# Key transposes over three PSUM banks, prompt value sums one unit later, value loads begun by SyncE

## The edit

Four edits.

1. A third bank. Key turns go to banks 0, 1, 7, 0, ... in a circle (`TP_BANK`); the turns of the heads and of the decode weights stay in banks 0 and 1. `transpose_unit` now waits for the copy of the last turn that used the same bank (`tp_before`). The six transposes of the prompt's keys ahead of the attention go over three banks too.
2. The step `probs` is cut in two. `probs` keeps the three transposes; the new step `sum` (`head_sum` on PE, `take` on DVE) does the wait for the copy, the three value matmuls and the taking out, and stands behind the next key or value unit. The next head's scores wait for the sums that stand before them in the list, which is one fewer.
3. SP issues the value units as well, behind the key units. The first output-projection weights (`wo`, 0) now follow the first value unit of group 1. POOL keeps only the stores, the 16 small ones now at its start.
4. The 32 page numbers of group 0 are read into registers of SP once, ahead of a layer's key units, and serve its key and its value units. Those of group 1 are still read unit by unit, for keys and for values.

```diff
 def attention_order():
...
             steps.append(("key", g, n) if phase < 2 else ("value", g, n))
+            if turned is not None:
+                steps.append(("sum", turned))
+                turned = None
             for kind in ("probs", "score"):
-                steps += [(kind, h) for h, at in enumerate(HEAD_PLACES[kind]) if at == (phase, n)]
+                heads = [h for h, at in enumerate(HEAD_PLACES[kind]) if at == (phase, n)]
+                steps += [(kind, h) for h in heads]
+                if kind == "probs" and heads:
+                    turned = heads[0]
...
-    return steps
+    return steps + [("sum", turned)]
...
+        TP_BANK[_u] = (0, 1, 7)[(4 * _k + _x) % 3] if _step[0] == "key" else None
...
+        TP_BANK[_u] = next(b for b in (0, 1) if b != TP_BANK.get(_u - 1))
...
+                held = page_numbers(sp, range(PAGES * GSEQ))
                 for n in range(2 * NU):
...
-                        numbers = page_numbers(sp, range(first, first + PAGES // 2))
+                        numbers = page_numbers(sp, range(first, first + PAGES // 2)) if g else held[first:first + PAGES // 2]
...
-                sp.wait_ge(d_scored, SCORES * (L + 1))
-                load(names[L, "wo", 0])
+                for n in range(2 * NU, UNITS):
...
+                    if m:
+                        numbers = page_numbers(sp, [PAGES * (GSEQ + s) + c for s in range(GSEQ)]) if g else held[c::PAGES]
+                    position_free(sp, L, n)
...
+                    if n == 3 * NU:
+                        sp.wait_ge(d_scored, SCORES * (L + 1))
+                        load(names[L, "wo", 0])
...
                 sp.wait_ge(d_o, OUTS * (L + 1))
+                sp.wait_ge(pv_done, 2 * HEADS * (L + 1))
...
             def transpose_unit(u, parts, dst):
-                if u >= 2:
-                    pe.wait_ge(tp_free, u - 1)
-                for o, src in zip(dst(bank(u % 2)), parts):
+                if tp_before[u] is not None:
+                    pe.wait_ge(tp_free, tp_before[u] + 1)
+                for o, src in zip(dst(tp(u)), parts):
...
-                    bank6_free(n, before("probs", ("score", n)))
+                    bank6_free(n, before("sum", ("score", n)))
...
+                def head_sum(n):
+                    m, h = HEAD_ORDER[n]
+                    pe.wait_ge(tp_free, units + UNIT_AT["probs", n] + 1)
+                    bank6_free(before("score", ("sum", n)), n)
                     o = bank(6)[:, 384:512]
...
-                    elif step[0] == "probs":
+                    elif step[0] == "sum":
                         take(step[1])
```

60 lines of the change are left out of this document (36 added, 24 removed).

## The computation

```python
def stick_breaking(q, k, v, qpos, sb_bias):          # heads b, past keys in pages of 128 rows
    z = jnp.einsum('bqhd,bkhd->bhqk', q, k).astype(jnp.float32) * scale
    z = z + sb_bias.astype(jnp.float32)[None, :, None, None]
    valid = kpos[None, :] < qpos[:, None]
    log_beta = jax.nn.log_sigmoid(z)
    log_keep = jnp.where(valid, jax.nn.log_sigmoid(-z), 0.0)
    later = lax.cumsum(log_keep, axis=3, reverse=True) - log_keep
    a = jnp.where(valid, jnp.exp(log_beta + later), 0.0).astype(v.dtype)
    return jnp.einsum('bhqk,bkhd->bqhd', a, v)
...
for layer in range(DEPTH):                            # 2
    qa, ka, va, qb, kb, vb = project(xp, w_in[layer])
    oa = dilated_prompt(qa, ka, va, slopes)           # prompt: 8 heads a, softmax over 3 windows
    ob = stick_breaking_prompt(qb, kb, vb, sb_bias[layer])   # prompt: 8 heads b
...
    past_k = cache_sb_k[layer][page_table].reshape(DEC_BATCH, PAST_LEN, N_HEADS_B, HEAD_DIM)
    past_v = cache_sb_v[layer][page_table].reshape(DEC_BATCH, PAST_LEN, N_HEADS_B, HEAD_DIM)
    ob_s = stick_breaking(qb_s, k_all, v_all, q_pos_sample, sb_bias[layer])   # samples
    oa_s = dilated_mixture(qa_s, k_ext, v_ext, q_rows_sample, slopes)
```

## Baseline

| | |
|---|---|
| median of 3 runs | 2305.43 us (2305.3 to 2305.72) |
| the profiled execution, its own time | 2314.72 us |
| its span, first to last instruction | 2312.9 us |
| PE busy | 2054.7 us (89%) |
| ACT, DVE, POOL busy | 304.5, 677.1, 135.1 us |
| chain that ended last, by engine | PE 80%, DVE 7%, ACT 4%, DMA 4% |
| mean granted TensorE clock | 0.925 of full speed |
| attention of layer 0 | 134.7 to 363 us |
| attention of layer 1 | 844.6 to 1068 us |
| HBM read and written | 603.33 and 72.74 MB |

### Profiler output for the unedited kernel

How to read it: one execution, slowest core, us unless ns; L and a number is a source line. 1 busy time by engine, 2 the same in 40 slices (tenths; PEclk the granted TensorE clock), 3 DMA queues, 4 the chain that set the end, 5 groups by cost and what they waited for, 6 DMA issues and landing times.

```text
span 2312.9 us, 23828 instructions
## 1 busy us (share of the span) xinstructions
PE 2054.7 (89%) x9394; PEld 915.3 (40%) x9394; DVE 677.1 (29%) x1051; ACT 304.5 (13%) x661; POOL 135.1 (6%) x248
## 2 busy tenths in 40 slices
PE   8988788999999998877889998999998899988783
PEld 4445333677434445433423333233343233422231
DVE  0144623344103135433512212331212322232114
ACT  0045212100000025412100000000000000000000
POOL 0001520000000000440000000000000000000000
PEclk9999867999999999977789998999999899989997
DMA  9266875699959336787239988385777598999992
GB/s 328 93 187 215 258 238 200 240 376 358 367 202 307 127 125 214 261 254 249 93 147 367 350 331 333 146 303 221 287 293 277 206 348 338 354 339 358 393 394 90
DMA packets 227251, 610.83 MB, mean 264 GB/s; under 512 B 13506, under 2 KB 16578, under 8 KB 224066
## 3 DMA queue, kind: packets, MB, share of 16 engines
q1 hardware_dynamic: 207298, 483.17, 57.6%
q0 software_dynamic: 19840, 126.11, 15.8%
HBM read 603.33 MB, written 72.74 MB: 292 GB/s over the span
## 4 chain that ended last, share of the span: by engine, by line
PE 80%; DVE 7%; ACT 4%; DMA 4%; issue 3%; SPq 2%; DVEq 0%; ACTq 0%
PE psum L1071 24%; PE psum L1082 12%; PE psum L996 8%; PE psum L816 7%; PE psum L1003 5%; PE psum L783 5%; PE psum L979 4%; DMA ring<-in_we_up 3%; PE psum L813 3%; PE psum L880 2%; PE psum L1089 2%; SPq L670 2%; PE psum L936 2%; ACT ring L1166 2%; PE psum L1049 2%
## 5 line engine op out<-in xcount | busy, mean ns | idle before, releaser
L1071 PE MATMUL psum<-ring,kv_or_h 128*64 128x512 f32 (+1 forms) x3072 | 604.7, 553 | 22.5 <-DMA ring<-in_we_up 10.8
L1071 PEld LDWEIGHTS psum<-ring,kv_or_h 128*64 128x64 f32 x3072 | 225.7, 140 | 395.0 <-issue 366.5
L1082 PE MATMUL psum<-ring,kv_or_h 128*64 128x512 f32 x1344 | 309.2, 616 | 15.5 <-ACT kv_or_h L1329 12.1
L1679 DVE TENSOR_SCALAR q_or_o<-q_or_o 128x512 f32<-128x512 f32 (+1 forms) x48 | 18.9, 394 | 606.6 <-ACT q_or_o L1322 606.6
L1082 PEld LDWEIGHTS psum<-ring,kv_or_h 128*64 128x64 f32 x1344 | 97.1, 142 | 205.5 <-issue 185.8
L783 PE MATMUL psum<-ident,ring 128*128 128x128 f32 (+1 forms) x952 | 144.7, 294 | 35.6 <-ACT ring L1166 27.8
L996 PE MATMUL psum<-xT,ring 128*128 128x288 f32 x704 | 173.9, 411 | 0.4 <-ACT xT L1177 0.4
L816 PE MATMUL psum<-ring,xT 128*128 128x512 f32 (+1 forms) x384 | 167.2, 594 | 0.0
L996 PEld LDWEIGHTS psum<-xT,ring 128*128 128x128 f32 x704 | 135.5, 193 | 38.4 <-ACT xT L1177 0.5
L783 PEld LDWEIGHTS psum<-ident,ring 128*128 128x128 f32 (+1 forms) x952 | 106.9, 147 | 110.4 <-issue 43.2
L1166 ACT COPY ring<-psum 128x512 f32<-128x512 f32 (+1 forms) x240 | 127.4, 572 | 120.1 <-PE psum L783 120.1
(11 more groups left out here) (214 smaller groups left out, 1329.3 us busy)
## 6 DMA issues: line engine op xcount, KB each, us to landing
ring<-in_we_gate SPq DMA_DIRECT2D x56, 2048.0 KB, 12.9
ring<-in_we_up SPq DMA_DIRECT2D x56, 2048.0 KB, 16.0
ring<-in_we_down SPq DMA_DIRECT2D x56, 2048.0 KB, 15.6
ring<-in_cache_sb_k SPq DMA_DIRECT2D x128, 256.0 KB, 3.4
ring<-in_cache_sb_v POOLq DMA_DIRECT2D x128, 256.0 KB, 3.6
out<-in_cache_swa_k POOLq DMA_DIRECT2D x16, 2040.0 KB, 11.3
out<-in_cache_swa_v POOLq DMA_DIRECT2D x16, 2040.0 KB, 12.1
ring<-in_w_in SPq DMA_DIRECT2D x12, 2048.0 KB, 18.6
```

What stands on the lines that cost most here:

```text
L1071: last = pe.matmul(b[BT * h:BT * h + BT, 0:width], x[:, k % FPC, k // FPC, :], moving, start=k == 0, stop=k == KD - 1)
L1082: last = pe.matmul(b[BT * h:BT * h + BT, :], hT_of[:, j, half, :], f[:, h * CH:(h + 1) * CH], start=first and half == 0 and j == 0, stop=f ...
```

## A guess before measuring

PE (89% busy) was taken to bound the kernel, losing time to waits and lower clock in attention. Gains of 34.7 us in layer 0 and 31.4 in layer 1, together 66, gave 2305.4 - 66 = 2239 us, range 2225 to 2268.

## On the chip

Change in run time: -2.7%.

The changed kernel takes 2246.8 us (median of 4 runs, 2240.06 to 2248.82) where the kernel before takes 2305.57 beside it (4 runs, 2305.3 to 2314.46): a ratio of 0.9731, with a 95% interval of 0.9699 to 0.9762. Predicted were 2239, with a range of 2225 to 2268. The profiled execution took 2248.82 us (span 2247.0), where the prediction made its sum against the profiled one of before and came to 2249.

A forecast was written before the change was run, and what follows sets the result against it.

The forecast's parts named there:

- Group 0's key phase: In attention: third bank saves 5.2 us and later sums 1.8, together 7.0 us a layer.
- Between the key phases, nothing: From head 4's scores through DVE and ACT: chain length untouched, PE's 2.90 us wait gives no gain.
- Group 1's key phase up to head 6's scores: Bank 3.1, sums 1.2, prompt transposes 0.5, and head 5's sum moved behind: scores come 5.5 us sooner.
- DVE then decides: From head 6's scores to the decode weights: 7.9 us in both layers, so layer 0 gains 6.2, layer 1 5.2.
- Value phase of group 0: Heads 8 and 9's scores come sooner, later work shifts along: gain 4.0 us in layer 0, 3.5 in layer 1.
- Value phase of group 1 and the end: Full clock, 4.45 us a head: gain 15.5 us in layer 0, 13.7 in layer 1, plus 1.5 each at the end.
- Rival 2: Group 1's last value units: landings replace the waits, last unit 5 us late in each layer, 2249 us; chance 0.08.
- Prompt key transposes: Ahead of attention: three banks for the prompt's key transposes gain 0.5 us a layer.
- The move gains nothing by itself; it must only not lose: Value loads from POOL to SP: PE waited for neither engine, so no gain is expected from the move alone.
- Held numbers: Ahead of a layer's keys: reading 32 numbers costs SP 17 us, covered by the projections; uncovered up to 17 a layer.
- Rival 3: Attention loads: one queue for everything is slower, 239 us for a layer's units at 228 GB/s, 2332 us; chance 0.04.
- rival 1: Last value phase: the clock swings on, a head costs 4.45 to 7.3 us, up to 2268 us in all; chance 0.22.

The follow-up runs named there:

- the first profile: The changed kernel, unedited, profiled beside its first timing (median 2246.8 us); that profiled execution took 2248.82 us.
- The experiment that undoes it alone: The changed kernel with the sums of heads 9 to 15 put back right behind their transposes; 2277.43 us, ratio 0.9864 to the kernel before.
- the changed kernel's second timing: The changed kernel, unedited, timed again in a later group; 2243.7 us, ratio 0.9707 to the kernel before; its profiled execution took 2243.15 us.
- the way of before: The changed kernel with POOL issuing value loads again, 16 stores in their midst, no numbers held; 2267.71 us, ratio 0.9793 to the kernel before.

## Looking back

### Why the prediction was right, and where not

**The sum held, by the profile.** 66 us were forecast between two profiled executions, 65.9 came. That it is so close is luck, as terms missed both ways: over both layers the key phase of group 1 gave 4.8 us more than forecast up to head 7's scores, and what lies ahead of head 0's scores 4.4 us more; the value phase of group 0 gave 3.8 us less, that of group 1 with the end 5.5 us less. By stage:

- *Group 0's key phase*, 7.0: stage A gave 6.9 and 6.9, and the first key unit ahead of it 0.5 and 1.0 more. The bank gave 5.4 of A alone, the sums alone 1.6 (1.8 predicted). But the 5.2 predicted for the bank were for 13 units, and the 5.4 are 11 units of 0.49 us. The prediction's 0.02 us for a restarted pipe stood on no row: the rows show 0.20 us beside a wait of 0.29.
- *Between the key phases, nothing*: from head 4's scores to the end of the long wait it was 11.03 us before and is 11.03 after (200.90 - 189.87, 191.53 - 180.50): the chain is untouched, as said, and PE's wait in it grew from 2.90 to 3.94.
- *Group 1's key phase up to head 6's scores*, 5.5: stage B gave 7.2 and 8.6. Undersized. The third bank alone gave 6.5 where I had 3.1: nine units of 0.49 us are 4.4, 0.45 came at the turns of the decode weights, where I had nothing, and 1.65 between head 4's scores and the second unit's decode scores (17.79 us before, 16.14 with the bank). There PE comes out of the long wait with one turn of the unit left and not two, and the half clock behind it is shorter (0.90 to 0.92 over that stretch with the bank, 0.79 before).
- *DVE then decides*: true, and it took that back. From head 6's to head 7's scores it is 23.7 us after and 23.4 to 24.4 before. I had measured the gain at the first value unit, which came 18.7 us sooner in layer 0; head 7's scores, which DVE releases, came 17.2 sooner.
- *Value phase of group 0*, 4.0 and 3.5: D gave 3.4 in layer 0 and 0.4 in layer 1, where the clock was half from head 8's to the first unit of group 1 (0.70 over the phase). I had priced this phase at the better clock for layer 1, by the rows of before, where it was one way of the swing.
- *Value phase of group 1 and the end*, 17.0 and 15.2: E gave 13.4 and 13.3 in the first profile, 17.8 and 13.3 in the second. The mechanism is what was predicted to the gap: 4.59 us for a head (4.45), a new wait of 0.42 (0.5), full clock; from group 1's first unit to the last head's transposes layer 0 took 35.1 us in the first profile and 30.8 in the second, layer 1 33.6 in both (32.4). The end behind it, priced at 1.5 us a layer, gave 0.6 and 0.9 in the first profile. The experiment that undoes it alone lost 18.1 and 14.5 in E. Rival 2 came true in a small form, in one layer of one profile: 4.3 us by a late unit.
- *Prompt key transposes*, 0.5 a layer: 3.94 to 3.38 and 3.94 to 3.37 us, right. Of the rest, 1.4 us ahead of each layer's prompt keys lie in stretches that the change does not touch; they were not followed, and head 0's scores of layer 0 begin between 136.6 and 140.9 us in the fourteen profiles.

**The step that was off** is the last one, from the profile to the median: "the median of the runs is 9.3 us less than that execution, so 2305.4 - 66". It made 2239 us where 2246.8 came. Three runs that agreed to 0.4 us looked like a fixed offset. 48 later runs of the same kernel spread over 2302.3 to 2319.9 us, with a mean granted clock from 0.931 (the fastest) to 0.921 (the slowest). The changed kernel's ten runs spread over 2240.1 to 2248.8, and its profiled execution was 2 us over its median, not 9.3. So the offset did not carry over. The likely reason is that the clock of the value phases of before swings another way each time, and that the edit takes most of that away. It is not shown: with the last sums at once the clock swung again (0.69), and yet those five runs spread over 2.6 us only. Taking the sum against the profile alone, 2249, was within 0.3% of both medians measured. For the same reason the gain itself is 59 us against the four runs of before in the result, and 71 us against its eleven beside the changed kernel's second timing (ratios 0.9731 and 0.9707).

**Loads.** "The move gains nothing by itself; it must only not lose" was right for the move alone (0.9997) and wrong as a price: with the other two parts in, the way of before costs 0.9793 against 0.9707. By itself is not the question for a part whose cover the other parts take away. The rows showed POOL busy for 27 us of that phase, but not the 16 stores between two units, and I didn't look for what else is in POOL's queue. Held numbers, priced as covered 17 us, are worth 10 us too (14 by the ratios), by the issue of the last units. Rival 3, one queue for everything, did not come: 314 GB/s went over it.

The Trainium skill ("TensorE: Matmul & The Clock Gate", A second HAM failure mode) says that small idle times between groups of matmuls make the clock swing. Here a gap of 0.42 us in every 4.59 left the clock at 1.00 for 30 us. With the sums at once a head of 6.19 us (289.05 to 295.24) had three, of 0.73, 0.62 and 0.66 us, and behind it the clock was at its lower level. So not every small gap does it, and rival 1, which rested on that, fell.

### What to carry to other kernels

Before pricing a moved load as hidden, list everything that its old and its new engine have in that queue, and ask again with PE at its new pace: parts that are worth nothing alone can be worth 20 us together (the loads: 0.9997 alone, 0.9793 against 0.9707 with the rest). Where the clock swings, taking short waits off PE pays twice, and a single late landing can give back more than its own length (4.3 us for 1.87). Where one engine's result is late, look at what stands ahead of it there that is needed only later; moving that (DVE's decode weights) gave some 10 us more, where hiding the last short waits (the sum two units later) gave none.
